# Four parts of a top-k in place of two, a mixer in another order, and 64 of 512 weighted row sums on VectorE

### What is the reference?

```python
for l in range(DEPTH):                       # DEPTH = 2, x is 256 x 1024, float32
    h = _rmsnorm(x, norm_mix[l])
    z = h @ w_in[l]                          # 1024 -> 2464 columns
    # oa: differential attention, ob: latent attention, oc: gated MLP, od: dilated attention
    x = x + jnp.concatenate([oa, ob, oc, od], axis=-1) @ w_out[l]
    x = x + _peer(_rmsnorm(x, norm_ffn[l]), peer_w_q[l], peer_sub_keys[l], peer_u[l], peer_v[l])
return _rmsnorm(x, final_norm)

def _peer(xc, w_q, sub_keys, exp_u, exp_v):  # for each chunk of 128 tokens
    q = (xc @ w_q).reshape(PEER_CHUNK, PEER_HEADS, 2, half)
    s = jnp.einsum('thce,cne->thcn', q, sub_keys)
    sv, si = lax.top_k(s, PEER_TOPK)
    cand = (sv[:, :, 0, :, None] + sv[:, :, 1, None, :]).reshape(...)
    cidx = (si[:, :, 0, :, None] * N_KEYS + si[:, :, 1, None, :]).reshape(...)
    top, pos = lax.top_k(cand, PEER_TOPK)
    eidx = jnp.take_along_axis(cidx, pos, axis=-1)
    g = jax.nn.softmax(top, axis=-1)
    a = jax.nn.gelu(jnp.einsum('td,thkd->thk', xc, exp_u[eidx]))
    return jnp.einsum('thk,thkd->td', g * a, exp_v[eidx])
```

### What was edited?

`DVE_SLOTS = [3]` gives the picks of slot 3, every eighth of a tile, to a path that the kernel already has: VectorE itself adds the v rows times the weight into x, behind the dot of two picks later.

```diff
-    DVE_SLOTS = []
+    DVE_SLOTS = [3]
...
-    AHEAD = 20
+    AHEAD = 28
     PACE_BY_POINT = (
-        ("in", 2), ("lam", 1), ("z0", 3), ("z1", 3), ("z2", 3), ("z3", 3), ("latent", 2), ("latent2", 2),
-        ("z4", 1), ("z5", 2), ("cT", 1), ("diff", 4), ("z6", 1), ("gate", 3), ("gate2", 2), ("z7", 1), ("dil", 6),
-        ("diffT", 2), ("pv diff", 2), ("mla", 1), ("dilT", 1), ("pv dil", 2), ("mlaT", 2), ("pv mla", 2), ("mixed", 4),
-        ("mixed2", 2), ("mixT", 1), ("proj0", 3), ("proj1", 5), ("ffn", 2), ("ffn2", 2), ("h2T", 1), ("peerq0", 3),
-        ("keys0", 4), ("peerq1", 1), ("keys1", 1), ("top0", 2), ("top1", 2), ("pairs0", 2), ("pairs1", 2),
-        ("onehot", 2),
+        ("in", 2), ("lam", 2), ("z0", 4), ("z1", 4), ("z2", 4), ("z3", 4), ("latent", 0), ("latent2", 1),
+        ("z4", 4), ("z5", 4), ("cT", 1), ("diff", 3), ("gate", 1), ("gate2", 1), ("z6", 4), ("mlaT", 1), ("mla", 2),
+        ("z7", 4), ("dil", 2), ("diffT", 2), ("pv diff", 1), ("mlaP", 1), ("pv mla", 1), ("dilT", 1), ("pv dil", 1),
+        ("mixed", 2), ("mixed2", 1), ("mixT", 1), ("proj0", 6), ("proj1", 6), ("ffn", 1), ("h2T", 1), ("peerq0", 6),
+        ("keys0", 2), ("peerq1", 5), ("keys1", 1), ("top", 2), ("pairs", 2), ("onehot", 1),
     )
     PACE = {}
     for point, n in PACE_BY_POINT:
         PACE[point] = n + (list(PACE.values())[-1] if PACE else AHEAD)
     assert PACE["onehot"] <= PICKS - SLOTS, PACE
-    PACE_AHEAD = {"top0": 5, "top1": 8, "pairs0": 10, "pairs1": 12, "onehot": 15}
-    GROUPS = ("diff", "dil", "mla")
+    PARTS = 4
+    PART = PICKS // PARTS
+    PACE_AHEAD = {(1, "top"): 1, (1, "pairs"): 4, (1, "onehot"): 7, (2, "top"): 10, (2, "pairs"): 13, (2, "onehot"): 16,
+                  (3, "top"): 19, (3, "pairs"): 22, (3, "onehot"): 25}
+    GROUPS = ("diff", "mla", "dil")
...
-        jobs += [("qkT", "dil")] + more(0) + turn("diff")
-        jobs += [("mlaT", 0), ("mlaT", 1)] + more(1) + turn("dil") + turn("mla") + more(2, 3)
+        jobs += [("qkT", "dil")] + turn("diff") + turn("mla") + turn("dil") + more(0, 1)
         jobs += [("mixT", 0), ("mixT", 1)] + more(4) + [("h2T", 0), ("h2T", 1)]
         for j in range(2):
             jobs += [("peerq", j), ("keys", 2 * j), ("keys", 2 * j + 1)]
-            if j == 0:
-                jobs += more(*range(5, NW))
+            jobs += more(5, 6, 7) if j == 0 else more(2, 3)
...
-                    if not z_kept:
-                        act.wait_ge(rstd_ready, power_at("mix_in") + 1)
-                        own.go(A.activation(wide[:, t, :], x[:, t, :], ACT.Copy, scale=rstd[:, 0:1]), h_ready)
...
-                                own.go(A.activation(z[:, c * WC:(c + 1) * WC], take("z", c)[:, 0:WC], ACT.Copy), s_emptied)
+                                if c == 0:
+                                    act.wait_ge(rstd_ready, power_at("mix_in") + 1)
+                                own.go(A.activation(z[:, c * WC:(c + 1) * WC], take("z", c)[:, 0:WC], ACT.Copy, scale=rstd[:, 0:1]), s_emptied)
...
-                            own.go(A.activation(by_half[:, 4 * j:4 * j + 4, c, :], bank[:, :].rearrange("p (h n) -> p h n", h=4), ACT.Copy), s_emptied)
-                        if j == 0:
-                            empty_next(*range(5, NW))
+                            if j == c == 0:
+                                act.wait_ge(rstd_ready, power_at("ffn") + 1)
+                            own.go(A.activation(by_half[:, 4 * j:4 * j + 4, c, :], bank[:, :].rearrange("p (h n) -> p h n", h=4), ACT.Copy,
+                                                scale=rstd[:, 11:12]), s_emptied)
+                        empty_next(*((5, 6, 7) if j == 0 else (2, 3)))
...
-                        A.activation(h2_bank[:, cols], wide[:, t, cols], ACT.Copy).then_inc(h2_copied, 1)
-                    weigh_until(this, PACE_AHEAD["pairs1"] - ACT_LAG)
-                    exp_gates(1)
+                        A.activation(h2_bank[:, cols], wide[:, t, cols], ACT.Copy, scale=rstd[:, 11:12]).then_inc(h2_copied, 1)
+                    for part in range(1, PARTS):
+                        weigh_until(this, PACE_AHEAD[part, "pairs"] - ACT_LAG)
...
                     if not z_kept:
-                        pe.wait_ge(h_ready, 1)
+                        if both:
+                            pe.wait_ge(x_loaded[0], 16)
                         for j in range(2):
-                            turn_wide("hT", j)
+                            turn_wide("hT", j, x[:, t, :])
...
+                        elif c == 6:
+                            at("mlaT")
+                            pe.wait_ge(rotated["mla"], 1)
+                            for j, src in enumerate((mq, mk)):
+                                bank = fill("s", "mlaT", j)
+                                transposes(bank, [src[:, h, :] for h in range(HEADS)], rows_out=MQ).then_inc(s_filled, 1)
+                            at("mla")
+                            score("mla")
                     if both:
-                        pe.wait_ge(next_h, 1)
+                        pe.wait_ge(x_loaded[1], 16)
                         for j in range(2):
-                            turn_wide("next hT", j, 1)
+                            turn_wide("next hT", j, x[:, 1, :])
                     turn_heads("dil", Z_DQ)
                     at("dil")
                     score("dil")
-                    next_z(0)
                     at("diffT")
                     turn_and_weigh("diff")
-                    at("pv diff")
-                    pe.wait_ge(rotated["mla"], 1)
-                    for j, src in enumerate((mq, mk)):
-                        bank = fill("s", "mlaT", j)
-                        transposes(bank, [src[:, h, :] for h in range(HEADS)], rows_out=MQ).then_inc(s_filled, 1)
-                    at("mla")
-                    score("mla")
-                    next_z(1)
-                    at("dilT")
-                    turn_and_weigh("dil")
-                    at("pv dil")
+                    at("mlaP")
+                    turn_and_weigh("mla")
                     bank = fill("v", "sgu")
                     if t == 0:
                         pe.wait_ge(sgu_masked, 1)
                         last = nc.tensor.matmul(bank[:, 64 * g:64 * g + 64], sgu_sb[:, g, :],
                                                 z[:, Z_V + 64 * g:Z_V + 64 * g + 64], start=True, stop=True)
                     last.then_inc(v_filled, 1)
-                    at("mlaT")
-                    turn_and_weigh("mla")
-                    next_z(2, 3)
+                    at("dilT")
+                    turn_and_weigh("dil")
+                    next_z(0, 1)
...
-                    pe.wait_ge(h2_ready, 1)
                     for j in range(2):
-                        turn_wide("h2T", j)
+                        pe.wait_ge(h2_ready, j + 1)
+                        turn_wide("h2T", j, wide[:, t, :])
                     for j in range(2):
...
-                        if j == 0:
-                            next_z(*range(5, NW))
+                        next_z(*((5, 6, 7) if j == 0 else (2, 3)))
                     if gat:
...
-                    at("z7")
-                    wait_z(dve, NW - 1)
-                    rotate(z[:, Z_DQ:Z_DQ + 512].rearrange("p (n e) -> p n e", e=64), 8, 8, 4, rotated["dil"])
-                    normalise("diff")
-                    at("dil")
-                    mask("dil")
                     rotate(z[:, Z_KPE:Z_KPE + 32].rearrange("p (n e) -> p n e", n=1), 1, 16, 12, vector_step)
                     dve.wait_ge(s_emptied, S_AT["mq",] + 1)
                     rotate(mq[:, :, 64:MQ], HEADS, 16, 12, vector_step)
                     dve.wait_ge(mk_ready, 1)
                     own.link(V.tensor_copy(mk[:, :, 64:MQ], bc(z[:, Z_KPE:Z_KPE + 32], 1, HEADS)), rotated["mla"])
+                    at("z6")
+                    normalise("diff")
+                    at("mla")
+                    mask("mla")
+                    at("z7")
+                    wait_z(dve, NW - 1)
+                    rotate(z[:, Z_DQ:Z_DQ + 512].rearrange("p (n e) -> p n e", e=64), 8, 8, 4, rotated["dil"])
+                    at("dil")
+                    mask("dil")
+                    if both:
+                        dve.wait_ge(next_squared, 1)
+                        own.link(V.tensor_scalar(ms[:, NEXT:NEXT + 1], sumsq[:, NEXT:NEXT + 1], 1.0 / D, EPS, ALU.mult, ALU.add), vector_step)
+                        inverse_root(NEXT, 1, next_rstd)
                     at("pv diff")
                     weighed("diff")
-                    at("mla")
-                    mask("mla")
-                    at("pv dil")
-                    normalise("dil")
-                    weighed("dil")
+                    at("pv mla")
+                    normalise("mla")
+                    weighed("mla")
                     bank = take("sgu")
...
                         bank = take("proj", c)
-                        part = x[:, t, c * CH:(c + 1) * CH]
```

(108 more changed lines are left out.)

55 lines of the change are left out of this document (29 added, 26 removed).

### What did one profiled run look like?

The page is one execution under the profiler, slowest core; times in us unless marked ns, Lnnn a source line. Parts: engine busy times, 40 slices in busy tenths (PEclk is TensorE's granted clock), DMA queues, the critical chain, the costliest instruction groups (busy, mean ns, idle before and its releaser), DMA issues. The chain is left out here.

```text
span 1651.8 us, 15427 instructions
## 1 busy us (share of the span) xinstructions
PE 1330.7 (81%) x4028; PEld 668.4 (40%) x4028; DVE 966.3 (58%) x2547; ACT 635.2 (38%) x2016; POOL 971.9 (59%) x1030
## 2 busy tenths in 40 slices
PE   5887778789977679988996779978998787777776
PEld 4666223355632235444552235535563332222222
DVE  1527855745594955456576684564559695444444
ACT  2521334544343343445333343444434343333332
POOL 0001777647666666556666567554756777777772
PEclk9999899889999899989999899998999899999999
DMA  9152999979999999999999999998999999999996
GB/s 333 57 191 76 399 409 409 388 293 392 404 397 407 409 383 397 400 407 369 402 402 402 409 381 395 398 407 316 393 405 398 399 409 411 409 409 409 409 409 265
DMA packets 209926, 609.44 MB, mean 369 GB/s; under 512 B 18352, under 2 KB 76976, under 8 KB 209840
## 3 DMA queue, kind: packets, MB, share of 16 engines
q0 software_dynamic: 147456, 536.94, 82.3%
q1 hardware_dynamic: 60112, 69.14, 12.1%
q10 hardware_dynamic: 2272, 2.39, 0.5%
HBM read 607.34 MB, written 1.05 MB: 368 GB/s over the span
## 5 line engine op out<-in xcount | busy, mean ns | idle before, releaser
L721 PE MATMUL pe_sum<-rows_uv,diag 128*128 128x512 f32 x2048 | 990.7, 624 | 255.3 <-DMA rows_uv<-in_experts_v,expert 141.2
L970 DVE SCALAR_TENSOR_TENSOR rows_uv<-rows_uv,h_bank 128x1024 f32<-128x1024 f32 x512 | 607.9, 1219 | 277.3 <-DMA rows_uv<-in_experts_u,expert 260.1
L1310 POOL DMA_INDIRECT rows_uv<-in_experts_u,expert x512 | 483.6, 945 | 417.5 <-DVE expert L1289 158.4
L721 PEld LDWEIGHTS pe_sum<-rows_uv,diag 128*128 128x128 f32 x2048 | 377.3, 196 | 820.9 <-issue 604.8
L1321 POOL DMA_INDIRECT rows_uv<-in_experts_v,expert x512 | 487.8, 953 | 234.4 <-issue 124.9
L496 ACT ACTIVATE gelus<-dots 128x1 f32<-128x1 f32 x512 | 102.1, 199 | 570.8 <-DVE rows_uv L970 567.6
L507 ACT ACTIVATE diag<-id_sb,weights 128x128 f32<-128x128 f32 x512 | 205.6, 402 | 27.9 <-PE pe_sum L721 11.7
L501 ACT ACTIVATE weights<-gelus,gate 128x1 f32<-128x1 f32 x512 | 150.7, 294 | 16.6
L833 PE MATMUL s_bank<-ring,hT 128*128 128x308 f32 x320 | 88.8, 433 | 1.6 <-ACT hT L554 1.6
L833 PEld LDWEIGHTS s_bank<-ring,hT 128*128 128x128 f32 x320 | 62.5, 196 | 30.6 <-issue 11.5
L595 ACT ACTIVATE z<-s_bank 128x308 f32<-128x308 f32 x24 | 10.2, 424 | 115.1 <-PE s_bank L833 115.1
(11 more groups left out here) (176 smaller groups left out, 819.1 us busy)
## 6 DMA issues: line engine op xcount, KB each, us to landing
ring<-in_w_in SPq DMA_DIRECT2D x20, 1232.0 KB, 25.4
ring<-in_w_out SPq DMA_DIRECT2D x14, 1024.0 KB, 17.1
ring<-in_w_q SPq DMA_DIRECT2D x14, 1024.0 KB, 26.4
rows_uv<-in_experts_u,expert POOLq DMA_INDIRECT x512, 10.8
rows_uv<-in_experts_v,expert POOLq DMA_INDIRECT x512, 10.9
rows_uv<-in_w_in SPq DMA_DIRECT2D x4, 1232.0 KB, 13.7
rows_uv<-in_w_out SPq DMA_DIRECT2D x2, 1024.0 KB, 13.4
z<-in_ffn_gains SPq DMA_DIRECT2D x4, 512.0 KB, 7.5
```

The lines of the kernel that those rows point to most:

```text
L721: last = nc.tensor.matmul(pe_sum[c][:, :], diag[:, i % DIAGS, :], rows_uv[:, 1, p % SLOTS, c * CH:(c + 1) * CH], start=(p == PE_SLOTS[0]), ...
L970: V.scalar_tensor_tensor(rows_uv[:, 0, b, :], rows_uv[:, 0, b, :], 1.0, h2_bank[:, :], ALU.mult, ALU.mult, accum_out=dots[:, p:p + 1]).the ...
L1310: G.indirect_dma_start(rows_uv[:, 0, b, :], None, experts_u, bass.IndirectOffsetOnAxis(ap=expert[:, tile % T, p:p + 1], axis=0)).then_inc( ...
```

### What were the times without the change?

| | before |
|---|---|
| time, median of 3 runs | 1652.15 us (1650.92 to 1655.59) |
| profiled execution | 1653.65 us, span 1651.8 us |
| mean granted TensorE clock | 0.956 |
| busy: TensorE, VectorE, ScalarE, GpSimd | 1330.7, 966.3, 635.2, 971.9 us |
| DMA moved | 609.44 MB, mean 369 GB/s, 536.94 MB of it the gathers |
| gathers (GpSimd's queue) | 82.3% of 16 DMA engines' span |

### What happened to the run time?

Slower: a run takes 2.8% more time than it did.

The kernel after takes 1697.03 us (1695.1 to 1701.57, 4 runs) beside 1651.54 us for the kernel before in the same session: ratio 1.0281, 95% interval 1.0245 to 1.0317. It is 45 us slower. The profiled execution took 1697.0 us (span 1695.1) beside a span of 1651.8 us before.

The account below looks back on a forecast made before the run. DMA was taken to bound the kernel once gathers run (609.44 MB at 409 GB/s, 1490 us). From 1652 us, 20 off the opening and 12 off later holes gave 1620 us, range 1600 to 1643 in 8 cases of 10.

Parts of the forecast that it names:

- 20 us off the opening: Serial start before gathers run: shorter first part of top-k, shorter norm chain and earlier work together save about 20 us.
- scores ahead of weighings, and 64 fewer sums on TensorE, take 12 us off: Transfer holes after the opening, where the mixer's chain holds up sums on TensorE: about 12 of 63 us go.
- 64 fewer sums: TensorE: four matmuls of 624 ns per sum, over an eighth of 990.7 us busy, are taken away.
- a lag of some 10 us fits into the slots: Hand-over with four parts: 28 picks at about 3 us each against 2.6 of DMA; the slots absorb the lag.
- 78 us beside DMA, hidden: VectorE, busy 58% of the span: 64 sums of about 1.2 us, hidden where eight slots cover its bursts.
- it counts one for one: Opening before gathers run: it is serial, so time saved there comes fully off the kernel; together about 20 us.
- two heads in place of four in the first part of top-k: Opening: first part of top-k estimated at 14 us in place of 25.5, so 11 to 12 us go.
- The shorter norm in front of it: Opening: chain from the residual's second half to normalised rows becomes one multiply of half the width, saving 4 to 5 us.
- All that lies ahead of the norm: Opening: transposing x unscaled at the start and fewer pieces of the next projection inside the mixer save some 5 us.
- The way to slower that the prediction named: VectorE waits behind sums, mixer and top-k slip, slots run dry some 12 us per hand-over: 1665 us; slower 0.05.

### Why was the prediction wrong?

I predicted 1620 us, 20 us off the opening and 12 us off holes in the transfers. The kernel took 1697 us, 45 us more than before. Three parts of the change cost time, each shown by a run, and the gains were too small to stand against them. One way through the runs, from 1653.8 us before: the new order of the mixer with the norm factors applied late takes 9.5 us off, the new pace table adds 26, four parts of top-k add 14.5 and the sums on VectorE 12.3. Another order of the steps could share them out otherwise: the table was changed back in one kernel only.

**The main cause: the new pace table, 26 us.** The table says how many picks of the tile before stand at each point of the mixer. The change redistributed them, and put four of them in front of each of the last two input chunks. With top-k in two parts, all sums on TensorE and the new mixer order, the kernel took 1670.2 us with the new table and 1644.3 us with the picks spread as before. In one mixer VectorE needed 20.5 us with the new table from the latent group's scores to the rotation behind the last chunk, and 7.7 us with the old one. In the kernel with the whole change picks 64 to 96 of the third tile took 107.3 us against 93.0 before, so the loss is there, too. Which entries of the table cost most was not told apart. The prediction gave the table no term at all; this is its largest error.

**Holes in the transfers: "scores ahead of weighings, and 64 fewer sums on TensorE, take 12 us off" held in its first half.** With the old pace, the new order and the late norm factors make the kernel 9.5 us faster than before (ratio 0.9927, interval 0.9904 to 0.9951), and picks 64 to 96 of the four tiles took 10.1 us less. Order, factors and moved loads were not told apart. That this is near 12 us is in part luck: the 12 us counted the relief by the sums, which the other half of the step got wrong, and the 9.5 us hold what the opening gave.

**The hand-over between tiles: "a lag of some 10 us fits into the slots" failed.** In the hand-over the first 28 picks of a tile are worked on between the parts of its own top-k. The lag was sized about right, 12 us each on average. With four parts, three quarters of a tile's top-k lie among its own first picks in place of half, and VectorE was busy 71.5 of 74.9 us in such a stretch without the new sums, 75.3 of 78.7 with them. That is 2.8 us a pick; I had said 3. What was wrong is that it would be hidden. It comes once in each of four tiles, VectorE has next to no idle time in this stretch, and twice in it there are some 8 us without a dot, at which GpSimd runs out of free slots for 4.6 us. The first 28 picks of the four tiles took 49.6 us more in all than before, of which the next 36 picks gave 24.7 back. With the dots of the first 28 picks cut to an eighth of their columns the kernel with four parts and all sums on TensorE fell from 1684.7 to 1662.5 us, and the transfers ran at 409 in place of 367 GB/s there. Against two parts, four cost 14.5 us net (1684.7 against 1670.2), as they also take top-k out of the mixer's time.

**The sums: "78 us beside DMA, hidden" failed in part.** Their size was right, 82.1 us for 64 of 1.28 us. On the kernel before they alone took it from 1653.2 to 1662.1 us; on top of the rest of the change they took 10 us with two parts (1670.2 to 1680.6) and 12 us with four (1684.7 to 1697.0). A part of this is the full hand-over, where three of a tile's 16 lie. VectorE also waited for ScalarE's weight in front of a sum: 49.5 us in 14 waits after the change, 32.7 us with two parts and the rest as after, 12.0 us with the sums as the only change. That these waits are the rest of the cost was argued from the trace and not tried. The Trainium skill, "PSUM — Partial Sum Buffer", section "Engine vs sequencer instructions", states that the queues of VectorE, ScalarE and GpSimdE are strict FIFO. The trace agrees: behind 10 of the 14 waits the next dot began at once, with no wait of its own.

**The opening: "it counts one for one" failed.** The first gather started 15.1 us sooner, against some 20 forecast. Of the terms, two heads in place of four in the first part of top-k gave 11.2 us (11 to 12 forecast). The shorter norm in front of it gave 1.6 us in place of 4 to 5, since the rows were ready at 113.7 us but TensorE was in a chunk of the next tile's projection until 116 us. All that lies ahead of the norm gave 2.3 us in place of 5. And the first dot started 1.5 us later than before, at 165.8 us. VectorE waited 16.7 us for the gates, which ScalarE makes only behind two chunks of the next tile's projection. The eight slots absorbed the lead, and then GpSimd stood still for 5.5 us. I took the first gather as the end of the serial chain; the end is the first dot, since from it on slots come free.

**Relief on TensorE: "64 fewer sums" was mis-sized.** An eighth fewer sum matmuls should have taken 124 of 990.7 us; they took 61 (929.5 us), as a matmul's mean rose from 624 to 664 ns while the mean granted clock fell from 0.956 to 0.902.

As ratios to before, the same way through the runs: new order and late norms 0.9927, with the new pace 1.0100, with four parts 1.0190, with the sums 1.0281.

The range to 1643 was too narrow for a change of four things at once, three of which moved work onto or in front of VectorE. The way to slower that the prediction named, dry slots at each hand-over for 1665 us, is a part of what happened, by the four parts more than by the sums; the pace of the mixer was not in it, and its chance of 0.05 was far too small.

### What carries over to other kernels?

Where the start of a transfer hangs on a buffer being worked off, count a shorter chain up to the first release and not up to the first transfer. In a loop paced by a table the table is part of the cost: work put in front of a serial chain holds that chain by the time of its whole path through the other engines, here 20.5 against 7.7 us between two steps, with four picks in front in place of one. And before work is moved into a stretch, read each engine's busy share in that stretch: VectorE had 55 of 64 us there before, though its share of the span was 58%.

### What did the runs show of the hardware?

With matmuls taken away, those that stayed ran slower. In each pair of kernels that differ only in the 64 sums, the mean granted TensorE clock is lower with the sums on VectorE: 0.918 against 0.956 on the kernel before, 0.898 against 0.950 with two parts, 0.902 against 0.937 with four. On the kernel before the mean of a sum's matmul rose with it from 624 to 660 ns. The granted clock has two levels, 1.2 and 2.4 GHz, and the stretch behind a wait was partly at the lower one here. With two parts, all sums on TensorE and the new pace, 12 sum matmuls behind an idle time of 4.8 us took 8.46 us at a mean granted clock of 0.63; with the old pace 12 of them took 5.37 us in the same mixer at 1.00.

Halving an instruction on VectorE does not halve its time. The one-hot steps took 1.22 us over 1024 elements a partition, and 0.69 us over 512, so 12 instructions in place of 6 cost 0.96 us more, and the 24 of a tile in place of 12 twice that. The Trainium skill, "VectorE: DVE Perf Modes", section "The TRN2 errata — SBUF-src ops pay a fixed extra latency per instruction", gives (N+151)/0.96 ns for a float32 add of two tensors. As an estimate for the one-hot steps that is 1224 and 691 ns. The traces agree, though these steps compare and multiply: the multiplication took 1224 ns before and 691 ns after.
